# Second mixer: all taps of the last channel block of the convolution on VectorE and ScalarE

## The diff under test

All taps of block 3 become ScalarE's and VectorE's. ScalarE does tap 0 with the bias (as it did for blocks 1 and 2), VectorE taps 1 to 30. The matmuls of TensorE, ScalarE's copy from PSUM and GpSimd's diagonals go away. The portions of VectorE's taps behind the second head's states are 19, 13, 13 and 4, where they were 17, 10, 10 and 2.

```diff
 # TensorE, stage mlstm
-        taps = iter(range(MIXED, 31))          # MIXED = 20
-        def convolve(n):
-            for _ in range(n):
-                j = next(taps)
-                b = ps.take(("conv",), ("act", "conv", 3), hold=True) if j == MIXED else ps["conv",]
...
-                p.wait_ge(*done("pool", "diag", j))
-                e.matmul(b.t[:, :], diag[j % 2], up[:, 3, j:j + 512], start=(j == MIXED), stop=(j == 30)).then_inc(
-                    *p.inc("conv", j))
...
         states(0)
         states(1)
-        convolve(31 - MIXED)
         product("og", U_O[0], 1, "act")
         numerator(0)
...
         b = ps.take(("lnm",), ("dve", "lc", 3))
-        p.wait_ge(*done("dve", "conv", 3, MIXED - 1))
+        p.wait_ge(*done("dve", "conv", 3, 30))
 # ScalarE
-        for m in (1, 2):
+        for m in (1, 2, 3):
             p.wait_ge(*done("dve", "ca", m))
             e.activation(acc[:, m, :], up[:, m, 0:512], ACT.Identity, bias=col("conv_b_2", m), scale=col("conv_w_2", m)).then_inc(
                 *p.inc("conv", m))
...
-        p.wait_ge(*done("pe", "conv", 30))
-        e.activation(acc[:, 3, :], ps["conv",].t[:, :], ACT.Identity, bias=col("conv_b_2", 3)).then_inc(*p.inc("conv", 3))
 # VectorE
-        taps = iter([(m, j) for m in range(4) for j in range(1 if m in (1, 2) else 0, 31 if m < 3 else MIXED)])
+        taps = iter([(m, j) for m in range(4) for j in range(1 if m else 0, 31)])
...
         states(0)
         states(1)
-        convolve(17)
+        convolve(19)
         convert(U_OUT2[0])
         states(2)
         numerator(0)
-        convolve(10)
+        convolve(13)
         numerator(1)
         states(3)
-        convolve(10)
+        convolve(13)
         numerator(2)
-        convolve(2)
+        convolve(4)
         numerator(3)
 # GpSimd
-        for j in range(MIXED, 31):
-            if j > MIXED + 1:
-                p.wait_ge(*done("pe", "conv", j - 2))
-            e.tensor_scalar(diag[j % 2], ident, col("conv_w_2", j * 4 + 3), None, ALU.mult).then_inc(*p.inc("diag", j))
```

More of the change, by code:

```diff
@@ L513, in build @@
     lsq = [scr[:, 0, :], scr[:, 1, :], at("lsq", O_HL + 8192, [512]), at("lsq", O_HL + 8704, [512])]
-    MIXED = 20
     COMING = (4, 5, 0, 1, 2, 3, 6, 7)
-    diag = [C("dftc")[:, 0:128], C("dftc")[:, 128:256]]
     biasF, Mf, wf = (at("rowsF", o, [512], FR) for o in (O_ROW, O_SQS, O_RST))
@@ L1196, in pe_program @@
         p.stage("mlstm")
-        taps = iter(range(MIXED, 31))
-        def convolve(n):
-            for _ in range(n):
-                j = next(taps)
-                b = ps.take(("conv",), ("act", "conv", 3), hold=True) if j == MIXED else ps["conv",]
-                if j == MIXED:
-                    p.wait_ge(*done(*b.before))
-                    p.wait_ge(*done("dve", "ca", 3))
-                p.wait_ge(*done("pool", "diag", j))
-                e.matmul(b.t[:, :], diag[j % 2], up[:, 3, j:j + 512], start=(j == MIXED), stop=(j == 30)).then_inc(
-                    *p.inc("conv", j))
-                if j == 30:
-                    ps.drop(b)
         def value(c, i):
@@ L2821, in convolve @@
                 else:
-                    first = j == (1 if m in (1, 2) else 0)
+                    first = m and j == 1
                     p.wait_ge(*(done("act", "conv", m) if first else done("dve", "conv", m, j - 1)))
@@ L3265, in pool_program @@
         e.memset(qkp[:, :, 0:3], 0.0).then_inc(*p.inc("z2"))
-        p.wait_ge(*done("pe", "mlp"))
-        for j in range(MIXED, 31):
-            if j > MIXED + 1:
-                p.wait_ge(*done("pe", "conv", j - 2))
-            e.tensor_scalar(diag[j % 2], ident, col("conv_w_2", j * 4 + 3), None, ALU.mult).then_inc(*p.inc("diag", j))
         p.stage("route")
```

## The program it belongs to

```python
def causal_depthwise_conv(x, w, b):          # w: (31, 512)
    width, ch = w.shape
    y = lax.conv_general_dilated(
        x, w[:, None, :].astype(x.dtype), window_strides=(1,), padding=[(width - 1, 0)],
        dimension_numbers=("NWC", "WIO", "NWC"), feature_group_count=ch)
    return y + b.astype(x.dtype)

def hybrid_mixer(...):
    ...
    u = conv_a * jax.nn.sigmoid(conv_gate)
    u = causal_depthwise_conv(u, conv_w, conv_b)
    u = jax.nn.silu(layernorm(u, conv_ln_g, conv_ln_b))
    ...
    (q, k, v, o, i, f: a chunked mLSTM, four chunks of 128 tokens, four heads, gives hm)
    ...
    y = jnp.concatenate([u, hm], axis=-1)
    return jnp.einsum("bse,ed->bsd", y, w_out)
```

## Where the time went without the edit

| | before |
|---|---|
| median of 3 runs, us (lowest to highest) | 1639.07 (1639.03 to 1639.95) |
| the profiled execution, us (its span) | 1640.95 (1639.2) |
| PE busy over the span | 1594.7 us, 97% |
| DVE busy over the span | 1244.4 us, 76% |
| ACT busy over the span | 917.4 us, 56% |
| POOL busy over the span | 271.7 us, 17% |
| 910 to 920 us: PE, DVE, ACT, POOL busy | 9.35, 9.64, 1.32, 4.20 us |
| 920 to 930 us: PE, DVE, ACT, POOL busy | 9.25, 9.54, 0.69, 3.74 us |
| 950 to 960 us: PE, DVE, ACT, POOL busy | 9.73, 7.48, 1.56, 0.00 us |

### One profiled run, no edit

The page is one execution under the profiler, slowest core; times in us unless marked ns, Lnnn a source line. Parts: engine busy times, 40 slices in busy tenths (PEclk is TensorE's granted clock), DMA queues, the critical chain, the costliest instruction groups (busy, mean ns, idle before and its releaser), DMA issues.

```text
span 1639.2 us, 20501 instructions
## 1 busy us (share of the span) xinstructions
PE 1594.7 (97%) x8382; PEld 1318.8 (80%) x8382; DVE 1244.4 (76%) x1415; ACT 917.4 (56%) x1089; POOL 271.7 (17%) x187
## 2 busy tenths in 40 slices
PE   6999999999999999999999999999999999999994
PEld 4768867668988989898888778888888888888883
DVE  3545876887668747475799975699999999999994
ACT  3423245543444435352744244588888888888874
POOL 0000030000047232310000102211211211221201
PEclk9999999999999999999999999999999999999997
DMA  9206822004122313231222102699999999999993
GB/s 393 80 26 250 302 76 78 1 0 159 73 103 78 135 72 129 78 129 52 88 93 78 52 26 93 234 419 383 379 373 387 378 355 371 371 373 366 384 359 116
DMA packets 55462, 323.32 MB, mean 197 GB/s; under 512 B 12753, under 2 KB 13777, under 8 KB 18756
## 3 DMA queue, kind: packets, MB, share of 16 engines
q1 hardware_dynamic: 43584, 307.91, 49.3%
q0 software_dynamic: 9504, 8.43, 2.3%
q10 hardware_dynamic: 2276, 5.62, 0.9%
HBM read 323.99 MB, written 23.07 MB: 212 GB/s over the span
## 4 chain that ended last, share of the span: by engine, by line
PE 93%; DVE 2%; DMA 2%; ACT 1%; issue 1%; POOL 0%; SPq 0%; ACTq 0%; POOLq 0%; DVEq 0%
PE ps L597 25%; PE ps L1496 21%; PE ps L1523 11%; PE ps L1106 7%; PE ps L786 5%; PE ps L1368 3%; PE ps L1029 3%; PE ps L762 2%; PE ps L1480 2%; PE ps L819 1%; PE ps L1505 1%; PE ps L893 1%; DMA cst<-in_cst 1%; PE ps L1017 1%; PE ps L1019 1%
## 5 line engine op out<-in xcount | busy, mean ns | idle before, releaser
L2266 DVE TENSOR_TENSOR wlo<-raw,whi 128x2048 fp32r<-128x2048 f32 x248 | 565.6, 2302 | 117.8 <-ACT whi L1575 117.7
L1575 ACT ACTIVATE whi<-raw 128x2048 fp32r<-128x2048 f32 x248 | 470.2, 1912 | 137.0 <-PE ps L1496 35.4
L1496 PE MATMUL ps<-whi,xH 128*128 128x512 f32 x512 | 202.7, 396 | 0.3 <-DVE xL L2368 0.3
L1496 PE MATMUL ps<-whi,xL 128*128 128x512 f32 x512 | 200.2, 391 | 0.0
L1496 PE MATMUL ps<-wlo,xH 128*128 128x512 f32 x512 | 199.4, 389 | 0.0
L597 PE MATMUL ps<-hH,whi 128*128 128x512 f32 x352 | 138.7, 394 | 0.3 <-ACT dmax L2075 0.3
L597 PE MATMUL ps<-hH,wlo 128*128 128x512 f32 x352 | 137.1, 390 | 0.0
L597 PE MATMUL ps<-hL,whi 128*128 128x512 f32 x352 | 137.0, 389 | 0.0
L3315 POOL DMA_INDIRECT sum_scratch<-yb,idt x30 | 48.7, 1625 | 421.7 <-ACT yb L2207 407.9
L1496 PEld LDWEIGHTS ps<-whi,xL 128*128 128x128 f32 x512 | 96.1, 188 | 20.7
L1496 PEld LDWEIGHTS ps<-whi,xH 128*128 128x128 f32 x512 | 96.2, 188 | 19.4 <-DVE xL L2368 0.5
(11 more groups left out here) (533 smaller groups left out, 3520.4 us busy)
## 6 DMA issues: line engine op xcount, KB each, us to landing
raw<-in_experts SPq DMA_DIRECT2D x192, 1024.0 KB, 7.7
raw<-in_streamed SPq DMA_DIRECT2D x92, 1024.0 KB, 4.9
xT<-in_x SPq DMA_DIRECT2D x1, 2048.0 KB, 8.6
sum_scratch<-xN ACTq DMA_DIRECT2D x2, 1024.0 KB, 9.2
Y<-sum_scratch SPq DMA_DIRECT2D x4, 512.0 KB, 5.2
out<-Y SPq DMA_DIRECT2D x4, 512.0 KB, 3.0
h_scratch<-hN SPq DMA_DIRECT2D x4, 384.0 KB, 2.6
ctxT<-in_ctx SPq DMA_DIRECT2D x1, 1024.0 KB, 26.1
```

What stands on the lines that cost most here:

```text
L1496: ins = e.matmul(b.t[:, :], l, w, start=(kk == 0 and i == 0), stop=(kk == 7 and i == 2))
L1575: e.activation(u.hi, u.raw, ACT.Copy).then_inc(*p.inc("hi", n, on="hi"))
L2266: e.tensor_tensor(u.lo, u.raw, u.hi.bitcast(F32), ALU.subtract).then_inc(*p.inc("lo", n, on="lo"))
```

## Timing with the edit

New time over old: 1.0026, so close to no change.

The changed kernel takes 1644.22 us (median of 9 runs, 1642.81 to 1645.70) where the kernel before takes 1639.95 us (median of 9, 1639.03 to 1641.45): a ratio of 1.0026, 95% interval 1.0018 to 1.0034. It became slower by 4.3 us. The profiled execution took 1645.70 us with a span of 1643.9 us, against 1640.95 and 1639.2 us before.

A forecast was written before the change was run, and what follows sets the result against it. The prediction took TensorE's chain and a nearly pauseless VectorE as both full: 12.1 us off the chain and 14.9 us of waiting onto it, 1639.07 + 2.8 = 1641.8 us, between 1639.8 and 1644.0 us.

The forecast's parts named there:

- TensorE carries the stage, and the diagonal matmuls take 12.1 us of it: Diagonal matmuls stand on the chain from 913.57 to 925.65 us; removing them takes 12.1 us from TensorE, which becomes idle time.
- VectorE's last tap ends at 962.2 us: On VectorE, ten more taps add 7.71 us and a closed weight-half wait saves 2.65 us, moving the end from 957.14 us.
- TensorE reaches the layer norm early and waits for the tap: At TensorE's layer norm: VectorE's last tap sets its start, about 962.2 us, 2.8 us later than before.
- The clock as a way to end slower: Long pauses cost TensorE its clock, and the layer norm at half speed loses 1.7 us, for 1643.5 us.
- Nothing behind the layer norm takes the delay back: Centred heads, variances and output projection follow on TensorE without slack, so the 2.8 us delay stays to the end.
- most likely within 0.2%: Whole kernel against the one before: within 0.2% chance 0.54, slower by over 0.2% 0.40, faster by over 0.2% 0.06.
- the clock case: At the layer norm: long pauses drop TensorE's clock, 1.7 us lost at half speed, ending at 1643.5 us.

## Looking back

### Why the prediction missed, and where it was right

The main cause of the loss: the layer norm of the convolution, with which the rest of the kernel on TensorE begins, starts when both VectorE's last tap and TensorE are there, and the change made both later. It started at 959.44 us before and at 964.23 us after. Ten more taps moved the last tap from 957.14 to 962.05 us, 2.6 us past the old start; and TensorE, left without work for 3.3 and 6.2 us, fell to 1.2 GHz and arrived another 2.2 us after the tap. With idle matmuls in the pauses and nothing else changed, the clock stayed at 2.4 GHz and the layer norm started 0.06 us after the tap (1643.16 and 1643.30 us in two timings, where the changed kernel took 1644.22 and 1644.55).

The taps are the larger part. With idle matmuls in the pauses and all taps the kernel took 1643.16 us, with idle matmuls and ten taps left out 1635.43 us, on the same chip: 7.7 us for ten taps. The kernel before took 1639.73 us there, so TensorE's relief alone, without more taps for VectorE, is worth 4.3 us, less than the taps cost.

- *TensorE carries the stage, and the diagonal matmuls take 12.1 us of it.* Right. That taking them away buys nearly nothing once VectorE has ten more taps was right too, but by a balance that the prediction did not have. With the diagonal matmuls kept on TensorE as idle work beside all taps on VectorE, the layer norm started 0.2 us later than in an execution of the changed kernel whose VectorE was at the same point at the same time: the last tap was 1.24 us later, and TensorE came 1.1 us behind it instead of 2.2 us.
- *VectorE's last tap ends at 962.2 us: 7.71 us for ten taps, less a closed wait of 2.65 us.* Right: 962.05 us, in an execution that began these taps 0.35 us earlier than before. The wait closed, though not by TensorE's earlier product alone: with the diagonal matmuls kept, 1.09 us of it stayed, so the two more taps in front of it filled the other 1.6 us. The taps kept their pace: 19 took 14.92 us, where 17 had taken 13.34 us, 0.785 us each in both.
- *TensorE reaches the layer norm early and waits for the tap, so the layer norm starts at 962.2 us.* This is the step that failed. TensorE came 2.2 us after the tap. It restarted at 948.37 us at half clock, and the product before the layer norm took 8.59 us there, where it had taken 5.78 us. From the restart to the layer norm it was 15.9 us, where the same work had taken 10.0 us; at that pace TensorE would have been there at 958.4 us by this estimate, ahead of the tap. The sum put all of the pause down as free waiting; part of it was paid for later.
- *The clock as a way to end slower, 1.7 us for 1643.5 us.* The right mechanism, set as the less likely case. It was sized on one low stretch of about 3.4 us at half speed; here the low level lasted from before 945 us to past 960 us, and the layer norm lost 2.2 us although VectorE's last taps covered the rest. Both traces of the changed kernel have it. By the timed medians the loss is 1.06 and 1.25 us, so these don't tell whether 1.7 us was too small.
- *Nothing behind the layer norm takes the delay back.* Right. From its start to the end it is 679.8 us before and 679.7 us after (678.4 us in a second trace of the changed kernel).
- *1641.8 us, between 1639.8 and 1644.0 us, most likely within 0.2%.* Measured 1644.22 us, slower by 0.26% (0.18 to 0.34%): just past the upper end of the range. The forecast put 2.8 us on a base of 1639.07 us; the base measured with the result is 1639.95 us, so 0.9 us of the 2.4 us between 1641.8 and 1644.22 us is the base's. As a difference, 2.8 us were forecast, about 4.4 us in the clock case, and 4.3 us measured. Of the 4.8 us by which the layer norm is later in the traces, 2.6 us are the taps, as forecast, and 2.2 us the clock. The timed runs with and without idle matmuls differ by 1.06 and 1.25 us in their medians, with intervals that overlap, so the size of the clock's part rests on the traces.

That the clock and not VectorE sets the rest shows best where ten taps were left out, so that VectorE had no more to do than before the change and TensorE 12.1 us less. The kernel took 1638.45 us, 0.9990 of the kernel before (0.9981 to 1.0000), and its layer norm started 4.6 us after the last tap. With 29 idle matmuls added, it took 1635.43 us, 0.9974 (0.9962 to 0.9986), and the layer norm followed the tap by 0.44 us.

In the changed kernel's trace the 512-column passes of the product before the layer norm come at two paces:

```profile
...
956.65 0.63 PE L595 MATMUL ps<-hL,whi 128*128 128x512 f32 x1
957.08 0.63 PE L595 MATMUL ps<-hH,wlo 128*128 128x512 f32 x1
...
962.07 0.39 PE L595 MATMUL ps<-hL,whi 128*128 128x512 f32 x1
962.29 0.39 PE L595 MATMUL ps<-hH,wlo 128*128 128x512 f32 x1
...
```

Starts lie 0.43 us apart in the first pair and 0.22 us in the second. In the Trainium skill, the page "TensorE: Matmul & The Clock Gate", in its section "The HAM clock gate", gives two states of the array's clock, 1.2 GHz by default and 2.4 GHz when busy, and says that activity releases the throttle. These rows agree with the two levels, 0.43 us being about twice 0.22 us.

### What to carry to other kernels

When work leaves TensorE and what it then waits for doesn't get faster, count the pause twice: it is idle time, and the work behind it may start at half clock. The work that TensorE still has between the pause and the meeting point should be summed at 1.2 GHz, and compared with the other engine's finish, before the pause is called free. Whether the clock is the cost can be tested without touching the computation: put idle matmuls into the pauses and see in the trace who ends the wait at the meeting point.

### What the runs showed of the hardware

The low clock of the second pause outlasted it by far. In the changed kernel TensorE worked from 948.37 us and was busy for 4.73 and 5.00 of the 5 us in the two windows from 950 to 960 us, both at 0.50; the window from 960 to 965 us shows 0.91. Read from the windows, the clock came back 12.5 us after the restart in both traces of the changed kernel, and some 9 us after it with ten taps left out. How soon it returned differed from trace to trace, and with it what a pause cost.

The first fall did not come in the pause itself. After the wait of 3.3 us in the changed kernel TensorE was back at work at 936.38 us, and the clock was still 1.00 from 936 to 937 us and 0.51 in the next microsecond; from 941 to 942 us it was 1.00 again.

The length of the pause alone did not decide it. With ten taps left out, TensorE waited 1.70 us for the first gated product, and the clock was 1.00 from 933 to 939 us. With the diagonal matmuls kept on TensorE as idle work beside all taps on VectorE, TensorE was busy for 5.00 of 5 us in each window from 930 to 945 us, two heads' numerators (runs of matmuls of 128 columns and of one) stood around a wait of 0.49 us, and the clock still fell near 949 us, to stay at 0.50 in the window from 950 to 955 us. Before the change the same numerators ran back to back, and the clock stayed at 1.00. Whether the short wait brought it down there wasn't tried.

GpSimd's eleven diagonals had cost VectorE nothing: with them or without, the 19 taps took 14.92 us, 0.785 us each.
